# Norm row loaded first and read from PSUM by tiles 0 and 1, identity products in TensorE's first waits, x's squares and norms five tiles ahead of v

### What does this kernel compute?

```python
def rms_norm(x, g):
    xf = x.astype(jnp.float32)
    var = jnp.mean(xf * xf, axis=-1, keepdims=True)
    return (xf * lax.rsqrt(var + EPS) * g.astype(jnp.float32)).astype(x.dtype)

def mixer_layer(x, p_l, ...):
    h = rms_norm(x, norm_pre)                       # x: tokens x 1024
    proj = h @ w_in                                 # 1024 x 5120
    u, v, g_sg, x_lru, g_lru = jnp.split(proj, ...)
    z = rms_norm(v.reshape(B, T, SG_HEADS, SG_HEAD_DIM), sg_norm...)   # 4 heads of 256
    s = chunk_spatial_mix(z, sg_w, sg_b)            # causal 128 x 128 mix in each head
    y_sg = u * s * jax.nn.silu(g_sg)
    ...                                             # conv, RG-LRU, merge, out, input embedding
```

### Which lines change?

The load of the norm rows is issued ahead of x's first tile. Tiles 0 and 1 multiply by the norm row as it stands in PSUM, and ScalarE's copy of it to SBUF (`npre`) moves behind them. The second norm row (`nsg`) is made after the transposes of tile 2 instead of those of tile 0. Twenty-four products of the identity with itself are issued while TensorE would wait: 16 before the transposes of tile 0, 8 behind them. In the lists of ScalarE, VectorE and GpSimd x now stands five tiles ahead of v instead of three. The statistics in `smalls` and the throw-away outputs of the squares get eight slots, and GpSimd's mask of the spatial weights moves from behind two refills into the loop. The diff, cut to its core:

```diff
-        smalls = sb("smalls", [128, 64], F32)
+        smalls = sb("smalls", [128, 84], F32)
...
-        def sx(t): return 3 * (t % 4)
-        def sv(n): return 12 + 6 * (n % 6)
+        def sx(t): return 3 * (t % 8)
+        def sv(n): return 24 + 6 * (n % 8)
...
             norm_row("npre", 0)
+            warm(16)
             transposes(0)
-            norm_row("nsg", 1024)
+            warm(8)
             v_quarter(0, 0)
             transposes(1)
             v_quarter(0, 1)
             transposes(2)
+            norm_row("nsg", 1024)
             transposes(3)
             v_pair(1)
...
             square_x(0)
-            act(out=npre, in_=psA[:, 0:2, :].rearrange("p a b -> p (a b)"), func=AF.Copy)._wait_ge(pe_norms, 1).then_inc(act_npre, 1)
             square_x(1)
             copy_hT(0)
             square_x(2)
-            act(out=nsg, in_=psA[:, 2:4, :].rearrange("p a b -> p (a b)"), func=AF.Copy)._wait_ge(pe_norms, 2).then_inc(act_nsg, 1)
+            act(out=npre, in_=psA[:, 0:2, :].rearrange("p a b -> p (a b)"), func=AF.Copy)._wait_ge(dve_xn, 2).then_inc(act_npre, 1)
             square_x(3)
             copy_hT(2)
+            square_x(4)
+            act(out=nsg, in_=psA[:, 2:4, :].rearrange("p a b -> p (a b)"), func=AF.Copy)._wait_ge(pe_norms, 2).then_inc(act_nsg, 1)
             square_v(0)
-            square_x(4)
+            square_x(5)
             square_v(1)
...
             for t in range(8, NT):
-                if t + 3 < NT:
-                    square_x(t + 3)
+                if t + 5 < NT:
+                    square_x(t + 5)
                 square_v(2 * t)
                 square_v(2 * t + 1)
...
             def norm_x(t):
                 if t == 0:
+                    ve.wait_ge(pe_norms, 1)
+                elif t == 2:
                     ve.wait_ge(act_npre, 1)
+                weight = psA[:, 0:2, :].rearrange("p a b -> p (a b)") if t < 2 else npre
...
             norm_x(0)
             norm_x(1)
+            norm_x(2)
             copy_hT(1)
-            norm_x(2)
             norm_x(3)
             copy_hT(3)
+            norm_x(4)
             norm_v(0)
-            norm_x(4)
+            norm_x(5)
...
             for t in range(8, NT):
-                if t + 3 < NT:
-                    norm_x(t + 3)
+                if t + 5 < NT:
+                    norm_x(t + 5)
                 norm_v(2 * t - 1)
                 norm_v(2 * t)
...
             for t in range(8, NT):
-                if t + 3 < NT:
-                    rstd_x(t + 3)
+                if t + 5 < NT:
+                    rstd_x(t + 5)
                 rstd_v(2 * t)
                 rstd_v(2 * t + 1)
...
+            sp.dma_start(out=norm_rows, in_=norms).then_inc(d_norms, 16)
             load_x(0)
-            sp.dma_start(out=norm_rows, in_=norms).then_inc(d_norms, 16)
             load_x(1)
```

More of the change, by code:

```diff
@@ L309, in junk_x, with junk_v @@
         def junk_x(t): return S[:, (t % 4) * 512:(t % 4 + 1) * 512].bitcast(BF16)
-        def junk_v(no): return S[:, 2048 + (no % 6) * 256:2304 + (no % 6) * 256].bitcast(BF16)
+        def junk_v(no): return S[:, 2048 + (no % 8) * 256:2304 + (no % 8) * 256].bitcast(BF16)
         def p_(u): return words(mg, (u % 3) * 4096, 1024)
@@ L377, in l0, with so @@
         def l0(u): return (u % 2) * 1024
-        def sx(t): return 3 * (t % 4)
-        def sv(n): return 12 + 6 * (n % 6)
-        def so(t): return 48 + 3 * (t % 4)
+        def sx(t): return 3 * (t % 8)
+        def sv(n): return 24 + 6 * (n % 8)
+        def so(t): return 72 + 3 * (t % 4)
         def wait_hT(te, t):
@@ L709, in square_v @@
                 b = BANKS[("v", no)][0]
+                if no >= 8:
+                    se.wait_ge(act_ssv, 2 * (no - 8) + 2)
                 se.wait_ge(pe_v, no + 1)
@@ L724, in scalar_engine @@
             square_x(2)
-            act(out=nsg, in_=psA[:, 2:4, :].rearrange("p a b -> p (a b)"), func=AF.Copy)._wait_ge(pe_norms, 2).then_inc(act_nsg, 1)
+            act(out=npre, in_=psA[:, 0:2, :].rearrange("p a b -> p (a b)"), func=AF.Copy)._wait_ge(dve_xn, 2).then_inc(act_npre, 1)
             square_x(3)
             copy_hT(2)
+            square_x(4)
+            act(out=nsg, in_=psA[:, 2:4, :].rearrange("p a b -> p (a b)"), func=AF.Copy)._wait_ge(pe_norms, 2).then_inc(act_nsg, 1)
             square_v(0)
-            square_x(4)
+            square_x(5)
             square_v(1)
-            square_x(5)
             copy_hT(4)
             square_v(2)
+            square_x(6)
             square_v(3)
-            square_x(6)
             square_v(4)
+            square_x(7)
             square_v(5)
-            square_x(7)
             square_v(6)
             copy_hT(6)
+            square_x(8)
             square_v(7)
-            square_x(8)
             square_v(8)
+            square_x(9)
             square_v(9)
-            square_x(9)
             square_v(10)
             copy_hT(8)
+            square_x(10)
             square_v(11)
-            square_x(10)
             square_v(12)
+            square_x(11)
             square_v(13)
             square_v(14)
+            square_x(12)
             square_v(15)
             for t in range(8, NT):
-                if t + 1 < TDMA and (t + 1) % 2 == 0:
-                    copy_hT(t + 1)
-                if t + 3 < NT:
-                    square_x(t + 3)
+                if t + 5 < NT:
+                    square_x(t + 5)
                 square_v(2 * t)
@@ L938, in norm_x @@
                     ve.wait_ge(d_hT[t % 4], 16 * ((t - 4 - TDMA) // 4 + 1))
-                stt(out=xn(t)[0:n, :], in0=xt(t)[0:n, :], scalar=smalls[0:n, sx(t) + 2:sx(t) + 3], in1=npre[0:n, :], op0=ALU.mult,
+                stt(out=xn(t)[0:n, :], in0=xt(t)[0:n, :], scalar=smalls[0:n, sx(t) + 2:sx(t) + 3], in1=weight[0:n, :], op0=ALU.mult,
                     op1=ALU.mult)._wait_ge(pool_rsx, t + 1).then_inc(dve_xn, 1)
@@ L981, in vector_engine @@
             norm_x(1)
+            norm_x(2)
             copy_hT(1)
-            norm_x(2)
             norm_x(3)
             copy_hT(3)
+            norm_x(4)
             norm_v(0)
-            norm_x(4)
+            norm_x(5)
             norm_v(1)
-            norm_x(5)
+            copy_hT(5)
             norm_v(2)
-            copy_hT(5)
+            norm_x(6)
             norm_v(3)
-            norm_x(6)
             norm_v(4)
+            norm_x(7)
             norm_v(5)
-            norm_x(7)
             norm_v(6)
-            norm_v(7)
             copy_hT(7)
             norm_x(8)
+            norm_v(7)
             norm_v(8)
+            norm_x(9)
             norm_v(9)
-            norm_x(9)
             norm_v(10)
+            norm_x(10)
             norm_v(11)
-            norm_x(10)
             norm_v(12)
+            norm_x(11)
             norm_v(13)
+            norm_x(12)
             norm_v(14)
             for t in range(8, NT):
-                if t % 2 == 0 and t + 1 < TDMA:
-                    copy_hT(t + 1)
-                if t + 3 < NT:
-                    norm_x(t + 3)
+                if t + 5 < NT:
+                    norm_x(t + 5)
                 norm_v(2 * t - 1)
@@ L1269, in gpsimd_engine @@
             rstd_x(3)
+            rstd_x(4)
             rstd_v(0)
-            rstd_x(4)
+            rstd_x(5)
             rstd_v(1)
-            rstd_x(5)
             rstd_v(2)
+            rstd_x(6)
             rstd_v(3)
-            rstd_x(6)
             rstd_v(4)
+            rstd_x(7)
             rstd_v(5)
-            rstd_x(7)
             rstd_v(6)
+            rstd_x(8)
             rstd_v(7)
-            rstd_x(8)
             rstd_v(8)
+            rstd_x(9)
             rstd_v(9)
-            rstd_x(9)
             rstd_v(10)
+            rstd_x(10)
             rstd_v(11)
-            rstd_x(10)
             rstd_v(12)
+            rstd_x(11)
             rstd_v(13)
             rstd_v(14)
+            rstd_x(12)
             rstd_v(15)
             for t in range(8, NT):
-                if t + 3 < NT:
-                    rstd_x(t + 3)
+                if t + 5 < NT:
+                    rstd_x(t + 5)
                 rstd_v(2 * t)
@@ L1299, in gpsimd_engine @@
                     refill(t)
+                if t == 13:
+                    ge.wait_ge(d_small[1], 16)
+                    ge.wait_ge(d_small[2], 16)
+                    ge.affine_select(out=sgw_f, in_=sgw_f, compare_op=ALU.is_ge, fill=0.0, base=0, pattern=[[0, 4], [1, 128]],
+                                     channel_multiplier=-1).then_inc(pool_mask, 1)
+                    sg = sgws_f[0:64].rearrange("p h (q t) -> p h q t", t=4)
+                    ge.affine_select(out=sg, in_=sg, compare_op=ALU.is_ge, fill=0.0, base=0, pattern=[[0, 4], [4, 16], [1, 4]],
+                                     channel_multiplier=-1).then_inc(pool_mask, 1)
+                    ge.wait_ge(pool_mask, 3)
```

(2 more changed lines are left out.)

### What did one profiled run look like?

How to read it: one execution, slowest core, us unless ns; L and a number is a source line. 1 busy time by engine, 2 the same in 40 slices (tenths; PEclk the granted TensorE clock), 3 DMA queues, 4 the chain that set the end, 5 groups by cost and what they waited for, 6 DMA issues and landing times.

```text
span 714.4 us, 10409 instructions; the slowest of 8 cores (710.6 to 714.4 us)
## 1 busy us (share of the span) xinstructions
PE 692.4 (97%) x3844; PEld 335.1 (47%) x3844; DVE 461.0 (65%) x563; ACT 339.0 (47%) x534; POOL 116.9 (16%) x230
## 2 busy tenths in 40 slices
PE   6899799999999999999999999999999999999995
PEld 2674244444444444444444444444444444444442
DVE  1676666689898998989993322412313266877878
ACT  4577344867768586766863112021021134334342
POOL 4578751010101001010111010010110111001000
PEclk9999999999999999999999999999999999999999
DMA  8975454230303023030347230330312596777553
GB/s 212 251 207 84 73 83 71 39 60 1 60 1 60 12 48 59 2 60 1 60 71 193 49 60 1 60 52 8 60 10 51 104 189 179 155 175 185 138 129 111
DMA packets 46420, 61.14 MB, mean 86 GB/s; under 512 B 28001, under 2 KB 28321, under 8 KB 45985
## 3 DMA queue, kind: packets, MB, share of 16 engines
q0 software_dynamic: 12240, 25.20, 22.1%
q1 hardware_dynamic: 34130, 35.27, 18.9%
HBM read 69.65 MB, written 9.72 MB: 111 GB/s over the span
## 4 chain that ended last, share of the span: by engine, by line
PE 82%; DVE 7%; POOL 4%; issue 3%; ACT 1%; DMA 1%; POOLq 0%; SPq 0%; DVEq 0%; ACTq 0%
PE psA L475 58%; PE psA L644 8%; PE psA L663 6%; POOL smalls L1249 2%; POOL smalls L1247 2%; PE psA L483 2%; PE psA L441 2%; PE psA L509 2%; PE psA L679 2%; PE psA L417 1%; PE psA L457 1%; PE psA L497 1%; DVE S L1068 1%; DVE ylru L1203 1%; DMA hT<-ylru 1%
## 5 line engine op out<-in xcount | busy, mean ns | idle before, releaser
L475 PE MATMUL psA<-hT,ring 128*128 128x512 bf16 x1536 | 339.4, 379 | 0.0
L475 PEld LDWEIGHTS psA<-hT,ring 128*128 128x128 bf16 x1536 | 148.6, 98 | 176.4 <-issue 0.4
L1239 POOL DMA_DIRECT2D ring<-wst x80 | 42.9, 549 | 418.9 <-PE psA L521 210.5
L855 ACT ACTIVATE S<-psA,hb 128x1024 f32<-128x1024 f32 x16 | 17.8, 1113 | 120.0 <-PE psA L475 116.4
L1030 DVE SCALAR_TENSOR_TENSOR mg<-mg,pv 128x1024 f32<-128x1024 f32 x48 | 61.6, 1283 | 4.5 <-ACT mg L773 3.3
L644 PE MATMUL psA<-ring,mg 128*128 128x512 bf16 (+1 forms) x272 | 61.2, 379 | 0.3 <-DVE zy L1176 0.3
L663 PE MATMUL psA<-hT,zy 128*128 128x512 bf16 (+1 forms) x272 | 61.5, 379 | 0.0
L893 ACT ACTIVATE ylru<-psA 128x1024 bf16<-128x1024 f32 (+1 forms) x17 | 17.4, 1023 | 84.3 <-PE psA L644 84.3
L475 PE MATMUL psA<-zy,ring 128*128 128x512 bf16 x256 | 56.7, 379 | 0.4 <-ACT S L855 0.4
L475 PE MATMUL psA<-ylru,ring 128*128 128x512 bf16 x256 | 56.6, 379 | 0.0
L1152 DVE SCALAR_TENSOR_TENSOR tsg<-tsg,psA 128x128 f32<-128x128 f32 x8 | 2.3, 288 | 82.4 <-PE psA L483 82.3
(11 more groups left out here) (125 smaller groups left out, 842.3 us busy)
## 6 DMA issues: line engine op xcount, KB each, us to landing
ring<-wst POOLq DMA_DIRECT2D x80, 256.0 KB, 5.9
yout<-ylru SPq DMA_DIRECT2D x16, 512.0 KB, 5.2
hT<-xin SPq DMA_DIRECT2D x15, 512.0 KB, 4.6
ylru<-xin SPq DMA_DIRECT2D x8, 512.0 KB, 13.7
mg<-xin SPq DMA_DIRECT2D x8, 512.0 KB, 14.2
hT<-wpg POOLq DMA_DIRECT2D x2, 1024.0 KB, 18.9
S<-pin POOLq DMA_DIRECT2D x1, 1056.0 KB, 11.5
wab<-wabx POOLq DMA_DIRECT2D x1, 512.0 KB, 7.5
```

Of the source, the lines that this page charges most:

```text
L475: m = mm(psA[:, BANKS[key][h], :], lhsT=ring[:, i % NRING, k, :], rhs=src[:, k, c0:c0 + 512], start=(k == 0), stop=(k == KC - 1))
L1239: ge.dma_start(out=ring[:, i % NRING].rearrange("p k n -> p (k n)"), in_=wst[i]).then_inc(d_r[i % NRING], 16)
```

### How fast was the old version?

| | |
|---|---|
| median of 3 runs | 715.77 us (715.55 to 716.52) |
| the profiled execution's own time | 715.49 us |
| its span on the slowest core (core 4) | 714.4 us |
| spans of the 8 cores | 710.6 to 714.4 us |
| busy: TensorE, VectorE, ScalarE, GpSimd | 97%, 65%, 47%, 16% |
| chain that ended last, by engine | PE 82%, DVE 7%, POOL 4% |

### What did the forecast say?

The prediction took the v stage's tail as bound by x standing too few tiles ahead, with GpSimd's list left after. Tail 5.0 plus head 0.3, minus 0.3 for clock, gave 5.0 us off: 710.8 us, range 707.8 to 714.6.

### Did it help?

New time over old: 1.0017, so close to no change.

The changed kernel is slower, by a little: 717.17 us median against 715.77 us, ratio 1.0017 (95% interval 1.0010 to 1.0025). The forecast was 710.8 us.

What follows compares the result with a forecast made beforehand.

Steps and rivals of the forecast that it cites:

- The head: Start of the kernel, up to GpSimd's v statistics at 24.33 us: expected 0 to 1 us earlier, counted as 0.3 us.
- The gain of the earlier first tile: Tile 0's path to its transposes at 11.40 us: reading PSUM removes a 1.0 us copy.
- The second row's cost: In the head: identity products and the later second row take back part of the copy's gain unless they raise the clock.
- strongest way to slower: TensorE stays at low clock, second row delays units 1 on by 3 to 4 us, bank waits eat tail's gain: 717.5 us.
- The tail: End of the v stage: x five tiles ahead puts transposes in place about two tiles earlier, 5.0 us off.
- the bound of the end: v stage's end: unit 33 needs unit 27's norm (84.89 us, 0.88 us), then 1.75 us of products; end 87.5 instead of 92.7.
- the slow last products: Last four units of v: 32 products take 8.87 us against 7.0 us; 1.9 us go to a clock that fell after the wait.
- a reserve of 1 us: In the head: tile 4's statistics moving ahead may give another 1 us, left out of the sum against gaps.
- The step to the end: From about 93 us TensorE is dense at full clock, so an earlier v-stage end passes on nearly in full.

Runs made afterwards that it cites:

- the lead alone: Kernel before with only x five tiles ahead of v (lists, eight statistics slots, mask in the loop), old head kept: 714.1 to 715.0 us, ratio 0.9973.

### Why was the prediction wrong?

**The main cause.** The change moved the second norm row, two float32 products, out of a wait of TensorE, and left the wait empty. Behind tile 0's transposes the row had filled the time until the first weights landed and cost next to nothing: with it there v's first product begins at 15.3 us on the median core, without it at 15.2 us. Between the transposes of tiles 2 and 3 it stands ahead of v's units 1 and on (v is made in 34 units). With the wait empty, TensorE idled 2.9 to 4.9 us, and six of eight cores were still at its lower speed (8 transposes in 1.03 to 1.06 us, where they take 0.61 us at the higher) when they came to the row: there it took 3.78 us, and the 32 products of units 1 and 2 behind it 4.6 to 6.1 us. With this one row put back and all else of the change kept, the kernel took 713.3 to 713.6 us, ratio 0.9956 to the kernel before, against 1.0017 for the change: 4.4 us. The start of v's unit 4 moved from 33.3 to 29.4 us on the median core with it.

**The place of the row costs this much only at the lower speed of TensorE.** On two of eight cores of the changed kernel the row took 1.98 us and the 32 products 3.8 us. These two ended at 710.2 and 711.0 us, no later than the cores of the kernel with the row back (710.1 to 712.4 us); the other six ended at 714.2 to 715.5 us. Over 17 executions no core ended between 712.1 and 713.8 us: 41 core spans of 136 lie below and 95 above, and each execution had at least three cores above, so the slower group always set the time. With 36 identity products instead of 8 in the idle time, and the row left where the change had put it, seven cores of eight ran the row in 1.98 us, and six ended between 708.3 and 709.5 us. The ratio was 0.9972, since in 6 of 9 executions one core or more was still late. Which cores are late was not settled: one that had idled 2.0 us was late, one that had idled 3.15 us was not, and in the changed kernel the two fast cores had idled 3.4 and 4.3 us.

**The head was the wrong term.** The prediction gave the head a gain of 0.3 us: GpSimd would reach v's statistics 0 to 1 us earlier. It reached them at 27.52 us instead of 24.33 us, 3.2 us later. All parts of the change in the head, put alone on the kernel before, made it slower, ratio 1.0023. Three things were misjudged. The gain of the earlier first tile (transposes at 10.24 instead of 11.40 us) ended at the weights: TensorE's first product of v waited 3.44 us for them, which the kernel before never showed, because the row stood in that time. The second row's cost was put at "part of it back", without a figure, when a row of the same kind took 3.75 us in the trace before. And the 24 identity products, which were to raise the clock, had not done so on six of eight cores by the time of the second row. The prediction did describe this outcome, as its strongest way to slower at 717.5 us, close to the measured 717.17 us, and left it outside its range. What remains of the new head with the row back is worth 1.4 us at unit 4 beside the kernel that has the lead alone (29.4 against 30.8 us); which of the earlier load, the reads from PSUM and the identity products brings it, no run tells.

**The tail was right in kind and too large.** The prediction saw that x three tiles ahead of v makes TensorE wait for the DMA transposes of the last tiles, and that five tiles remove it. They do: no such wait is left. It put the gain at 5.0 us. With the lead alone the kernel took 714.1 to 715.0 us, ratio 0.9973, 1.9 us off. The step that failed is the bound of the end. A unit can start only when the norm of the unit six before it has freed its PSUM bank. The prediction looked only at the last unit, 33, which needs unit 27's norm, took that norm's time from the kernel before, and found 87.5 us. But with x farther ahead, v's norms of the middle stand behind two more tiles of x and come later: unit 21's began at 73.38 us before and at 77.97 us with the lead alone (slowest cores). TensorE waits 4.6 us in five pieces for such norms, the last before unit 27, and unit 27 and the six behind it, 1.76 us each, follow without a gap, 12.3 us. With the lead alone the stage ended at 90.5 us on the median core. So a wait of 3.3 to 4.9 us for DMA on most cores became one of 4.6 us for norms, and what was gained is mainly what differed between cores: the longest DMA waits (3.49 us at once on one core) and the slow last products (8.87 us on the slowest core, 7.18 us on most others; the prediction took them for the rule). The end of the stage on the last core came from 92.6 to 91.3 us, on the median core only from 90.8 to 90.5 us. With the row back the same lead was worth 3.9 us. Of it, 1.7 us lie ahead of unit 4, since tile 4's norm comes earlier in the lists; the prediction had left that out of its sum as a reserve of 1 us. The rest is the tail, where three tiles of lead made the last 32 products slow (8.8 us) on five cores.

**What sets those waits on norms** is most likely GpSimd, which needs 4.31 us for a tile's three 1/rms, and 4.86 us where it also issues a load, against 3.5 us of TensorE's products. This is read from the traces; no run changed GpSimd's pace. Putting v's norm ahead of x's on VectorE took 0.5 to 0.8 us off the waits and nothing measurable off the time.

**The step to the end was right.** What the v stage gained or lost passed on: from its end to the last instruction the slowest core took 621.8 us before and 622.1 us after.

### What carries over to other kernels?

An engine's row that shows no wait may stand in the shadow of a wait: before moving work away, ask what the engine would wait for in its place, here weights that land at about 15 us. Ask too at which speed the engine then comes to the moved work. For a queue in order, follow every dependence forward to the end with the dense work behind it (unit 21's norm, on which unit 27 and the six behind it hang), not only the last one. And on eight cores a gain that most cores have is worth nothing until the slowest has it: read the end of the stage on every core.

### What did the runs show of the hardware?

The speed of TensorE in the first 30 us comes at two levels: the float32 row took 3.78 or 1.98 us, 8 transposes 1.01 to 1.06 or 0.61 us, 8 products of 256 columns 1.87 or 1.03 us. The granted clock in the profile shows this on some cores only. In the changed kernel, 24 to 28 us, core 4 and core 2 run the same work at the same low speed (busy time in us and count, by engine, then the granted clock):

```profile
core 4: us, PE busy (x) PEld busy (x) DVE busy (x) ACT busy (x) POOL busy (x), PEclk, DMA share, GB/s
24.00:28.00 4.00, 4.00 (x20) 2.24 (x19) 1.76 (x2) 2.73 (x7) 1.37 (x2) 0.50 1.03 236
```

```profile
core 2: us, PE busy (x) PEld busy (x) DVE busy (x) ACT busy (x) POOL busy (x), PEclk, DMA share, GB/s
24.00:28.00 4.00, 4.00 (x18) 2.04 (x17) 1.42 (x2) 2.39 (x6) 1.21 (x3) 1.00 1.03 251
```

Core 4 has 0.50, the level of 1.2 GHz; core 2 has 1.00 with as few products in the stretch, and both took 1.03 us for 8 transposes at 25 us. Here the durations are to be trusted, not the column. The Trainium skill, page "TensorE: Matmul & The Clock Gate", section "HAM oscillation — how this bites in real kernels", describes a kernel whose TensorE falls back to its half clock in waits for DMA. The run with 36 identity products agrees in kind on core 0: it had made them in 3.24 us (16 took 1.89 us before), idled 2.00 us for its weights, and the products behind were slow again (8 of 256 columns in 1.86 us, granted clock 0.50 from 16 to 24 us). In the changed kernel TensorE had not yet shown its higher speed when it began to wait. With the wait filled seven cores of eight were fast by the time of the second row, without it two were.

GpSimd's small TENSOR_SCALAR takes 0.19 us, but 1.28 us where it begins just after VectorE's norm of x (78.95 us after 78.91 us in the changed kernel, and so at each tile of x from 61.7 us on), and ends with it: 1.1 us of each tile's 4.31 us. The Trainium skill, page "SBUF — State Buffer", section "SBUF: two separate sides", says that a VectorE instruction with two SBUF inputs and a GpSimd instruction that reads SBUF exclude each other on a shared pair of ports for a whole instruction. The norm of x from tile 2 on reads two SBUF inputs, and the trace agrees with that. It also has the other case: tile 0's norm reads its row from PSUM, and a TENSOR_SCALAR in the middle of it takes its 0.19 us (core 2):

```profile
8.81 1.28 DVE L946 SCALAR_TENSOR_TENSOR ylru<-ylru,smalls,psA 128x1024 bf16<-128x1024 f32 x1 [7.46 <-POOL smalls L1256]
...
9.41 0.19 POOL L1254 TENSOR_SCALAR smalls<-smalls 128x1 f32<-128x1 f32 x1 [0.63 <-ACT S L701]
```

No run took the collision out of the later tiles, so what it costs the kernel is not shown.
